# Delta-rule heads with unnormalised keys and queries, a contiguous first inverse level and a shortened last one

### What is the reference?

```python
q, k, v = silu(conv3(qkv))                       # 4 heads x 128, 1280 tokens
q, k = l2_normalize(q), l2_normalize(k)          # x * rsqrt(sum(x*x) + 1e-6)
for d in (forward, backward):                    # chunks of tokens, q scaled by dk ** -0.5
    kb = k * beta
    lmat = where(strict, (kb @ k.T) * decay, 0)
    amat = lmat + eye                            # unit lower triangular
    u, w = solve(amat, [v * beta, kb * exp(gc)])
    for chunk in chunks:                         # s is the 128x128 state
        v_new = u - w @ s
        o = (q * exp(gc)) @ s + ((q @ k.T) * decay) @ v_new
        s = s * exp(gc_last) + (k * exp(gc_last - gc)).T @ v_new
o = o * rsqrt(mean(o * o) + 1e-6) * norm_w * silu(z)
```

### Which lines change?

- The products of the squares with a 128x128 matrix of ones, the logarithm and exponential over 1280 elements per partition, and the multiplications that normalise queries and keys are gone. Twenty products with one column of ones, put in the middle of the value projection, give the squared norms as one number per token; small ScalarE and VectorE instructions make scales of them. These go into the factors of beta, into the value tokens (ten ScalarE copies with a scale), into the copies inside the scan and, for the queries, into the floor of the output norm.
- The exponents of the decay are computed before the Gram matrices with no norms before them; beta times decay is one VectorE product and is applied to the Gram matrix directly. The value transposes move behind those of the Gram matrices, their copy moves to ScalarE, and the product of beta and values on GpSimd is gone.
- The first inverse level is written into contiguous matrices: `U2` and `D2` are identities into which a predicated copy with the contiguous mask `outer` puts the pairs that level 2 reads. `U` and `DD` get the same level by contiguous predicated copies over both directions (`first_pairs`). The transposes of the first level are gone.
- The last level (block size 64) makes its second product with the operands exchanged, in two halves of 64 columns, so that it gives the result that was transposed before; the copy and the transposes of that level are gone.
- The scan starts its first products before the last set is merged.

The diff, cut to its core:

```diff
...
                         if j == 2:
                             ada_products(0)
                             pe.wait_ge(conv_done, 1)
-                        last = project(j, PAB[1 - j % 2])
+                        last = project(j, PAB[1 - j % 2], range(4))
+                        if j == 2:
+                            pe.wait_ge(gate_exps, 3)
+                            pe.wait_ge(qk_squares, 2)
+                            for q in range(2):
+                                for cc in range(T):
+                                    last = mm(square_sums[:, q, cc:cc + 1], chunks(spare[4 + q])[:, cc], ones[:, 0:1],
+                                              start=True, stop=True)
+                            last.then_inc(square_sums_ps, 1)
+                        last = project(j, PAB[1 - j % 2], range(4, KT))
...
-                    for j in range(2):
-                        if j == 1:
-                            z_fill(3)
-                        pe.wait_ge(qk_squares, j + 1)
-                        pe.wait_ge(conv_done, 2 + j)
-                        for a, b in SPANS:
-                            last = mm(PAB[j][:, a:b], ones, spare[4 + j][:, a:b], start=True, stop=True)
-                        last.then_inc(qk_norms_ps, 1)
-
-                    pe.wait_ge(silu_done, 3)
-                    pe.wait_ge(qk_norms_log, 1)
-                    for cc in range(T):
-                        last = transposes(chunks(PAB[0])[:, cc], chunks(spare[3])[:, cc])
-                    last.then_inc(vtok_ps, 1)
-
-                    z_fill(1)
-                    pe.wait_ge(qk_norms_log, 2)
+                    pe.wait_ge(conv_done, 2)
                     pe.wait_ge(tri_gates, 2)
                     for a, b in SPANS:
                         for d in range(2):
-                            last = mm(PAB[1][:, a:b], (strictF, strictB)[d],
+                            last = mm(PAB[0][:, a:b], (strictF, strictB)[d],
                                       GT[:, d].rearrange("p c n -> p (c n)")[:, a:b], start=(d == 0), stop=(d == 1))
                     last.then_inc(exponent_ps, 1)
 
-                    z_fill(5)
-                    pe.wait_ge(qk_normed, 2)
-                    pe.wait_ge(vtok_ready, 1)
+                    pe.wait_ge(ada_rows_sb, 1)
+                    pe.wait_ge(key_log_ready, 1)
+                    z_fill(3)
+                    pe.wait_ge(silu_done, 2)
+                    pe.wait_ge(decay_ready, 1)
                     for g, (a, b) in enumerate(SETS):
                         if g == 2:
-                            pe.wait_ge(decay_ready, 1)
+                            pe.wait_ge(conv_done, 3)
                         for cc in range(a, b):
                             last = mm(GRAM[g][:, 256 * (cc - a):256 * (cc - a) + 256], kq[:, cc, 0], kq[:, cc],
                                       start=True, stop=True)
@@ -725,55 +728,81 @@
                     for g, (a, b) in enumerate(SETS):
                         pe.wait_ge(decayed, g + 1)
                         for cc in range(a, b):
-                            last = transposes(chunks(BACK[g])[:, cc - a], MT[:, cc])
+                            last = transposes(chunks(PROD[g])[:, cc - a], MT[:, cc])
                         last.then_inc(mt_ps, 1)
...
-                    z_fill(len(z_steps))
+                    z_fill(2)
+                    pe.wait_ge(silu_done, 3)
                     for g, (a, b) in enumerate(SETS):
-                        pe.wait_ge(lm_ready, g + 1)
                         for cc in range(a, b):
-                            last = transposes(chunks(PROD[g])[:, cc - a], LM[:, cc])
-                        last.then_inc(u_ps, 1)
-
-                    for i, s in enumerate(LEVELS[1:]):
+                            last = transposes(chunks(BACK[g])[:, cc - a], chunks(v_silu)[:, cc])
+                        last.then_inc(vtok_ps, 1)
+
+                    for i, s in enumerate(LEVELS[1:6]):
                         for g, (a, b) in enumerate(SETS):
-                            pe.wait_ge(u_merged, 3 * i + g + 1)
+                            if i == 0:
+                                pe.wait_ge(lm_ready, g + 1)
+                                pe.wait_ge(u2_ready, g + 1)
+                            else:
+                                pe.wait_ge(u_merged, 3 * i + g + 1)
                             for cc in range(a, b):
-                                last = mm(chunks(PROD[g])[:, cc - a], LM[:, cc], both_ways(U, cc, cc + 1, s), start=True, stop=True)
+                                last = mm(chunks(PROD[g])[:, cc - a], LM[:, cc],
+                                          both_ways(U, cc, cc + 1, s) if i else U2[:, cc], start=True, stop=True)
                             last.then_inc(prod_ps, 1)
+                        if i == 0:
+                            z_fill(3)
                         for g, (a, b) in enumerate(SETS):
                             pe.wait_ge(prod_sb, 3 * i + g + 1)
-                            pe.wait_ge(d_merged, 3 * i + g + 1)
+                            if i == 0:
+                                pe.wait_ge(d2_ready, g + 1)
+                                pe.wait_ge(vtok_ready, g + 1)
+                            else:
+                                pe.wait_ge(d_merged, 3 * i + g + 1)
                             for cc in range(a, b):
-                                last = mm(chunks(BACK[g])[:, cc - a], PP[:, cc], both_ways(DD, cc, cc + 1, s), start=True, stop=True)
+                                last = mm(chunks(BACK[g])[:, cc - a], PP[:, cc],
+                                          both_ways(DD, cc, cc + 1, s) if i else D2[:, cc], start=True, stop=True)
                             last.then_inc(back_ps, 1)
-                        if i < 3:
-                            if i == 0:
+                        if i == 0:
...
+                    for g, (a, b) in enumerate(SETS):
+                        pe.wait_ge(u_merged, 15 + g + 1)
+                        for cc in range(a, b):
+                            last = mm(chunks(PROD[g])[:, cc - a], LM[:, cc], both_ways(U, cc, cc + 1, 64), start=True, stop=True)
+                        last.then_inc(prod_ps, 1)
+                    pe.wait_ge(fill_out, 3)
+                    ada_products(1)
+                    for g, (a, b) in enumerate(SETS):
+                        pe.wait_ge(prod_sb, 15 + g + 1)
+                        pe.wait_ge(d_merged, 15 + g + 1)
+                        for cc in range(a, b):
+                            for d in range(2):
+                                half = slice(64 * d, 64 * d + 64)
+                                last = mm(chunks(PROD[g])[half, cc - a], DD[:, d, cc, half], PP[:, cc], start=True, stop=True)
+                        last.then_inc(u_ps, 1)
...
+                            elif x == 3:
+                                pe.wait_ge(u_merged, 18 + 2)
...
+                                act.wait_ge(floor_ready, 1)
+                                f(key_log, square_sums[:, 1], ACT.Ln, bias=eps_col).then_inc(key_log_ready, 1)
+                                act.wait_ge(key_log_ready, 1)
+                                f(key_norm, key_log, ACT.Exp, scale=0.5).then_inc(key_norms_ready, 1)
+                                f(key_scale, key_log, ACT.Exp, scale=-1.0).then_inc(key_norms_ready, 1)
...
+                    act.wait_ge(exponent_ps, 1)
+                    f(DM, chunks(PAB[0]), ACT.Exp).then_inc(decay_ready, 1)
                     silu(2)
-                    for i in range(2):
-                        act.wait_ge(qk_norms_ps, i + 1)
-                        f(spare[6 + i], PAB[i], ACT.Ln, bias=eps_col).then_inc(qk_norms_log, 1)
-                    for i in range(2):
-                        act.wait_ge(qk_norms_log, i + 1)
-                        f(spare[6 + i], spare[6 + i], ACT.Exp, scale=-0.5, bias=(qscale_col if i == 0 else 0.0)
-                          ).then_inc(qk_inv_norms, 1)
-                    act.wait_ge(exponent_ps, 1)
-                    f(DM, chunks(PAB[1]), ACT.Exp).then_inc(decay_ready, 1)
-                    act.wait_ge(fill_ps, 1)
-                    for half in range(2):
-                        f(zT[:, 512 * half:512 * half + 512], FILL[half], ACT.Silu).then_inc(z_out, 1)
-                    act.wait_ge(qk_normed, 2)
+                    for g, (a, b) in enumerate(SETS):
+                        act.wait_ge(mt_ps, g + 1)
+                        f(LM[:, a:b], chunks(PROD[g])[:, 0:b - a], ACT.Copy).then_inc(lm_ready, 1)
+                    act.wait_ge(key_norms_ready, 1)
+                    for g, (a, b) in enumerate(SETS):
+                        act.wait_ge(vtok_ps, g + 1)
+                        for cc in range(a, b):
+                            last = f(vtok[:, cc], chunks(BACK[g])[:, cc - a], ACT.Copy, scale=key_norm[:, cc:cc + 1])
+                        last.then_inc(vtok_ready, 1)
                     for i in range(6):
```

(160 more changed lines are left out.)

36 lines of the change are left out of this document (15 added, 21 removed).

### What did one profiled run look like?

The page is one execution under the profiler, slowest core; times in us unless marked ns, Lnnn a source line. Parts: engine busy times, 40 slices in busy tenths (PEclk is TensorE's granted clock), DMA queues, the critical chain, the costliest instruction groups (busy, mean ns, idle before and its releaser), DMA issues. The chain is left out here.

```text
span 4044.0 us, 51555 instructions
## 1 busy us (share of the span) xinstructions
PE 3764.1 (93%) x21087; PEld 2713.5 (67%) x21087; DVE 1132.4 (28%) x2508; ACT 886.0 (22%) x1931; POOL 730.3 (18%) x572
## 2 busy tenths in 40 slices
PE   5999999999969999999969999999996999999996
PEld 2576575755458888888846575675543888888884
DVE  3444454411331111111135354452125111111112
ACT  3333333302410000000043333331133100000001
POOL 0211112000112222222211112110011222222221
PEclk7999999999979999999979999999998999999998
DMA  7101101014258787777540101101143688777785
GB/s 265 59 29 41 60 6 58 7 32 177 89 180 274 258 277 265 263 260 267 186 123 23 60 6 58 49 21 33 58 156 137 208 269 274 257 266 265 268 277 179
DMA packets 353833, 610.70 MB, mean 151 GB/s; under 512 B 14344, under 2 KB 105710, under 8 KB 353744
## 3 DMA queue, kind: packets, MB, share of 16 engines
q1 hardware_dynamic: 338016, 566.44, 40.3%
q0 software_dynamic: 15744, 43.26, 4.5%
HBM read 557.24 MB, written 53.48 MB: 151 GB/s over the span
## 5 line engine op out<-in xcount | busy, mean ns | idle before, releaser
L1017 PE MATMUL ps<-area,ring 128*128 128x160 f32 x8192 | 1125.3, 300 | 5.1 <-DMA ring<-in_w_up_dram 5.1
L1017 PEld LDWEIGHTS ps<-area,ring 128*128 128x128 f32 x8192 | 1118.3, 191 | 5.9 <-issue 5.9
L601 PE MATMUL ps<-ring 128*128 128x512 f32 (+1 forms) x1440 | 529.1, 529 | 20.3 <-DMA ring<-in_w_in_dram 10.8
L601 PEld LDWEIGHTS ps<-ring 128*128 128x128 f32 x1440 | 275.5, 192 | 276.8 <-issue 265.1
L1034 PE MATMUL ps<-ring,area 128*128 128x512 f32 x1024 | 447.9, 595 | 0.0
L1266 ACT ACTIVATE area<-ps 128x160 f32<-128x160 f32 x256 | 77.6, 303 | 1530.1 <-PE ps L1017 1530.1
L1644 DVE TENSOR_TENSOR area<-ps,area 128x160 f32<-128x160 f32 x256 | 83.0, 324 | 1049.1 <-ACT area L1266 1049.1
L1034 PEld LDWEIGHTS ps<-ring,area 128*128 128x128 f32 x1024 | 191.9, 190 | 234.4 <-issue 232.5
L562 PE MATMUL ps<-cst,area 128*128 128x128 f32 x1476 | 201.2, 286 | 120.4 <-DVE area L1322 49.7
L562 PEld LDWEIGHTS ps<-cst,area 128*128 128x128 f32 x1476 | 176.4, 147 | 161.2 <-DVE area L1322 59.1
L910 PE MATMUL ps<-area,ring 128*128 128x512 f32 x600 | 273.2, 604 | 2.6 <-POOLq L338 2.6
(11 more groups left out here) (277 smaller groups left out, 3977.1 us busy)
## 6 DMA issues: line engine op xcount, KB each, us to landing
ring<-in_w_gate_dram SPq DMA_DIRECT2D x64, 2048.0 KB, 7.9
ring<-in_w_up_dram SPq DMA_DIRECT2D x64, 2048.0 KB, 12.8
ring<-in_w_down_dram SPq DMA_DIRECT2D x64, 2048.0 KB, 16.4
ring<-in_w_ada_dram SPq DMA_DIRECT2D x20, 2048.0 KB, 7.9
area<-xres SPq DMA_DIRECT2D x50, 512.0 KB, 4.1
ring<-in_w_in_dram SPq DMA_DIRECT2D x48, 512.0 KB, 5.1
area<-in_w_ada_dram SPq DMA_DIRECT2D x32, 512.0 KB, 13.7
xres<-area SPq DMA_DIRECT2D x28, 512.0 KB, 2.9
```

What stands on the lines that cost most here:

```text
L601: last = mm(dst[:, a:b], hw[:, j, k, :], hT[:, k, a:b], start=(k == 0), stop=(k == KT - 1))
L1017: last = mm(ps[:, at:at + CAP], slot(2 * half + i)[:, k, P * (m % 4):P * (m % 4) + P], xeT[b][:, k, :], start=(k == 0), stop=(k == KT - 1))
```

### What were the times without the change?

| quantity | value |
|---|---|
| time, median of 3 | 4045.56 us (4044.35 to 4047.4) |
| time of the profiled execution | 4045.81 us |
| span of the profiled execution | 4044.0 us |
| mean granted TensorE clock | 0.961 |
| TensorE matmul busy | 3764.1 us (93%) |
| VectorE busy | 1132.4 us (28%) |
| ScalarE busy | 886.0 us (22%) |
| GpSimd busy | 730.3 us (18%) |

### What happened to the run time?

Faster: a run takes 1.4% less time than it did.

The changed kernel took 3989.61 us (median of 4, 3988.55 to 3991.89) against 4046.02 us for the kernel before in the same comparison. The ratio is 0.986, with a 95% interval from 0.9848 to 0.9871: 56.4 us faster. The profiled execution has a span of 3986.7 us.

The account below looks back on a forecast made before the run. Value projection to scan was taken as nearly bound by TensorE's own work; 3 us of work plus 4 us of waits, with some clock 8 us a head, 64 us over eight heads, gave 3980 us, range 3954 to 4008.

Parts of the forecast that it names:

- The bound: Value projection to scan, 84.3 us a head: nearly bound by TensorE's own work, busy 75.9 us, filler included.
- dropped work: TensorE between value projection and scan: transposes of first and last level go, 1.28 us each; work falls about 3 us a head.
- part of the idle 8.4 us: TensorE's waits between value projection and scan: 4 to 5 us of the 8.4 stay idle, about 4 us a head won.
- The scan is unchanged in length.: Scan of each head: claimed to take as long as before, so no gain or loss was counted there.
- the price of the contiguous copies: VectorE's first inverse level: contiguous predicated copies should cost 1.68 us as in wide levels, against 5.95 us for three single-element ones.
- some clock: TensorE's clock, 0.96 from value projection to scan: a gain that takes 7 us a head to 8 us.
- block of one-column products: Norms on TensorE: six products with ones, about 4.7 us, become twenty one-column products, estimated at 3 to 5 us.
- Two narrow products for one: Last inverse level: the second product, 2.40 us, becomes twice as many half-width ones, priced at 2.4 to 3 us.
- The way to a slower kernel: VectorE's contiguous copies with a spread mask run slowly: about 30 us instead of 12, giving 4125 us; slower: chance 0.03.

### Why was the prediction right, and in which terms it was not?

**What the win is.** The main cause of the 56.4 us is that TensorE no longer waits for the other engines in the first half of the inverse, and the new order is what takes these waits away: the exponents and the Gram products come first, and the transposes of the values, with filler, stand behind them and cover VectorE's work on the first level. In the head that is read as the example, TensorE's idle time between value projection and scan fell from 8.4 to 3.5 us, 39 us over eight heads; the other third of the win is TensorE's own work. Gone are 1.9 us of waiting at the norms and the values, 3.8 us ahead of the two products of level 2, and 1.3 us ahead of the scan; 1.9 us ahead of the second product of level 4 are new.

With the value transposes, their copies and four steps of filler put back ahead of the Gram products, the changed kernel took 4075.3 us instead of 3989.6, and the idle time was back at 8.6 us. That is 29 us more than the kernel before took, so this run is not the old kernel again: the values still pass through ten ScalarE copies instead of one VectorE copy, filler of 3.6 us is missing behind the Gram products, and the dearer value projection and scan of the changed kernel are in it. It shows that the place of the values and of the filler together carries the win, and not how much is due to each. It shows too that the contiguous first level does not take the waits away by itself: that kernel had it, and TensorE waited 3.1 us for its copies. With only the normalisation taken out of the kernel before and the values still first, the kernel took 4036.6 us, 9 us less than before: TensorE merely waited for the values (3.74 us) instead of computing norms.

**The bound was read rightly.** The prediction said that the stretch from value projection to scan was nearly bound by TensorE's own work (75.9 of 84.3 us busy), so that only dropped work, about 3 us, and part of the idle 8.4 us, about 4 us, could be won, with 1 us from the clock: 8 us a head up to the scan. Measured were 9.0 us in the example head: 15.3 us less in that stretch, 6.2 us more in the value projection, where the norms now are. Of the 9.0 us, 4.9 are idle time and 4.2 work and clock together, so the sum up to the scan came near with its terms near too. The forecast of 3980 us lay 9.6 us below the measured 3989.6; that it lay no further off is in part luck, since the gain up to the scan was larger than forecast and made up for some of what the scan lost.

**The step that failed: "The scan is unchanged in length."** Moving the norms and beta out of the keys gives the second ScalarE copy of each scan item a scale from memory. It takes 0.36 instead of 0.27 us, the copies of an item stand on the chain of the scan, and the time from the start of the scan to the next head grew from 46.9 to 48.4 us, 12 us in eight heads. With that scale alone left out this time was 47.0 us, and the kernel took 3979.0 us, 10.6 us less. This term by itself is more than the miss of the sum. The Trainium skill, "ScalarE: Activation LUTs", section "What ACT_TABLE_LOAD costs", says that each pointer operand of 128x1 adds about 93 ns to an activation; the trace agrees, with 0.09 us between the two forms.

**A second step missed: the price of the contiguous copies.** They were to cost as much as a wide level's, 1.7 us for three. Those into `D2` did, at 1.70 us, but those into `U2` took 7.11 us, since two of the three had to share the time with GpSimd's mask products, and with the copies into the full matrices VectorE spent 15.4 us on the first level instead of 11.7. TensorE had other work meanwhile, so the copies did not hold up level 2; they were felt at level 4, whose second product waited 1.9 us for VectorE.

**The clock was counted once, with the wrong place.** The prediction gave "some clock" as a gain of 1 us a head. The inverse did get it back, from a granted clock of 0.96 to 1.00 over the stretch. But the block of one-column products, priced at 3 to 5 us and measured at 4.4 us, brought the clock down for the projection behind it, which cost 1.7 us. With the same products spread in threes between wide ones the clock stayed at full speed through the projection and the kernel took 3977.3 us, 12.3 us less.

**The last level was priced well.** Two narrow products for one, expected at 2.4 to 3 us, took 2.40 us, as much as the wide ones. With the old last level alone put back the kernel took 3997.2 us, so the new one brings 7.6 us in all, 0.95 us a head. Another 1.5 us a head came from the scan starting its first products ahead of the last merge, by the two traces: from the start of level 64 to the first product with the inverse the kernel before took 10.95 us, the changed one with the old last level 9.45 us, and the wait of 1.26 us ahead of the scan's first product is gone. No run undid it by itself.

**The way to a slower kernel did not come, but its price did show.** The prediction said that slow contiguous copies, 30 us where 12 were paid, would make the kernel slower; they came to 15.4 us. With level 2 reading the full matrices instead of the small ones they came to 9.0 us, the wait ahead of the second product of level 4 was gone, and the kernel took 3985.1 us, 4.5 us less: the small matrices are not part of the win. What the contiguous form of the first level brings in the new order, against single-element copies in that order, was not run, so it stays open.

### What carries over to other kernels?

When an operation is taken out in front of an engine that also waits for something else, look at what it will wait for next; here removing the norms alone won 9 us, and the larger part came only once the slow operand's preparation stood behind the critical products. When factors are moved through a formula, follow each one to where it lands: a scale that arrives on a serial chain is paid at every step of it. Put very narrow products between wide ones rather than in a block, and look behind every idle stretch of TensorE for the clock too: the same waits cost one head 6.1 us and another, where the clock fell behind them, 10.3 us.

### What did the runs show of the hardware that was not expected?

- TensorE's granted clock fell to its lower level (0.50) behind 4.4 us in which TensorE was busy all the time, but with products of one column only; with wide products between them it stayed at 1.00 through the value projection.
- The clock can also fall behind idle stretches, but the same wait does not always bring it down. In the kernel with the values first it was 0.66 over 10 us that begin in a wait of 2.62 us, and in that kernel's first head it stayed at 1.00 with a wait of 2.63 us at the same place.
- VectorE's predicated copies and GpSimd's products hold one another up, and which of them pays depends on the order. In the changed kernel the copy into `U2` that began ahead of GpSimd's first mask product took 0.74 us, and the two behind it ended 0.3 and 0.6 us after a mask product each, together with the first 7.11 us; the mask products took 3.29 and 2.95 us. In the kernel without the small matrices VectorE's three copies of twice the size took 3.24 us, GpSimd's first mask product beside them 5.79 us, and then VectorE's next three 5.72 us. The Trainium skill, "SBUF — State Buffer", section "SBUF: two separate sides", describes a port pair that VectorE and GpSimd share and that one of them holds for a whole instruction; the trace agrees with that, since the copy that began first was short and the later ones ended with the other engine's instruction.
- Twenty products with a 64-column stationary block took 2.40 us, as long as ten with 128 columns: two halves of the array ran side by side, with the two halves' passes of a chunk starting within 0.01 us of one another.
